# Constant products ahead of TensorE's waits in a twelve-step delta rule, in attentions and at layer ends

## The diff under test

`pe_busy` multiplies the identity by 256 columns of the constants, n times, into the bank that was just opened; the product that follows overwrites the bank. It is called once the bank is free and ahead of the wait for the operands: 8 times in each step of the delta rule (3 ahead of `et` of the first round, 2 and 1 within `e2`, 2 ahead of the second `e2g`), 4 times ahead of the first turn of each attention and once ahead of every second turn of the first 32 units of the attention that has modulation products beside it, 3 times ahead of the first turn of three layer ends, and 6 and 4 times ahead of one turned tile of two norms. At the layer ends the bank is now opened ahead of the wait for the operand.

```diff
--- before.py
+++ after.py
@@ -402,6 +402,11 @@
             if n < len(plan) and plan[n][6] and n not in split_on_pool:
                 dve_split(dve, n, between)
 
+    def pe_busy(pe, ps, n):
+
+        for _ in range(n):
+            pe.e.matmul(ps[:, 0:256], ident, CONST[:, 0:256], start=True, stop=True)
+
     def pe_take(pe, name, k0, kt, n0, n):
         c = taken["pe"]
         taken["pe"] += 1
@@ -675,10 +680,14 @@
             return first_y(pre[1] - 1)[2][:, t, :]
         return ar(1024 * t, 1024)
 
+    late_turns = {(("pre", 5), 4): 6, (("pre", 4), 4): 4}
+
     def pe_turn(pe, pre, t):
         for h in range(2):
             at = (pre, "turned", t, h)
             ps = K.open(pe, at)
+            if h == 0 and (pre, t) in late_turns:
+                pe_busy(pe, ps, late_turns[pre, t])
             pe.wait_ge(*V.of((pre, "xn", t)))
             for k in range(4):
                 done = pe.e.transpose(ps[:, k * P:(k + 1) * P], normed(pre, t)[:, (4 * h + k) * P:(4 * h + k + 1) * P], ident)
@@ -762,9 +771,11 @@
         for h, t in feat_order(tag, tiles):
             if before is not None and (h, t) in before:
                 before[h, t]()
+            ps = K.open(pe, (tag, "turned", t, h))
             if by_tile(tag):
+                if h == 0 and t == 0:
+                    pe_busy(pe, ps, 3)
                 pe.wait_ge(*V.of((tag, "in", t)))
-            ps = K.open(pe, (tag, "turned", t, h))
             for k in range(4):
                 done = pe.e.transpose(ps[:, k * P:(k + 1) * P], y(t, h * 4 + k), ident)
             done.then_inc(*B.put((tag, "turned", t, h)))
@@ -997,6 +1008,10 @@
                 parts = [(K.open(pe, (tag, "turned", n), 5), range(2))]
                 if nk > 256:
                     parts.append((K.open(pe, (tag, "turned high", n), 6), range(2, nk // P)))
+            if n == 0:
+                pe_busy(pe, parts[0][0], 4)
+            elif sides and n < 2 * FH_ and n % 2 == 0:
+                pe_busy(pe, parts[0][0], 1)
             pe.wait_ge(*A.of((tag, "exp", n)))
             for ps, blocks in parts:
                 for j in blocks:
@@ -2443,6 +2458,8 @@
         for hb in range(2):
             at = (D_, "et", n, m, hb)
             ps = K.open(pe, at)
+            if m == 0 and hb == 0:
+                pe_busy(pe, ps, 3)
             pe.wait_ge(*G.of((D_, "C", n, m)))
             pe.wait_ge(*V.of((D_, "y", n, m, hb)))
             pe_strips(pe, by_heads(ps, 32), half(h8(Cc[m]), hb), half(YS[n % 2], hb), at)
@@ -2453,6 +2470,8 @@
         for hb in range(2):
             at = (D_, "e2", n, m, hb)
             ps = K.open(pe, at)
+            if hb == m:
+                pe_busy(pe, ps, 2 - m)
             pe.wait_ge(*A.of((D_, "et", n, m, hb)))
             pe.wait_ge(*V.of((D_, "e", n, m, hb)))
             pe_strips(pe, by_heads(ps, 64), half(h8(VC), hb), PAIR[n % 2][:, :, 4 * hb:4 * hb + 4, :], at)
@@ -2461,6 +2480,8 @@
         for hb in range(2):
             at = (D_, "e2g", n, m, hb)
             ps = K.open(pe, at)
+            if m and hb == 0:
+                pe_busy(pe, ps, 2)
             pe.wait_ge(*V.of((D_, "e2t", n, m, hb)))
             pe_strips(pe, by_heads(ps, 32), half(h8(VC), hb), half(XS[n % 2], hb), at)
```

## The computation

```python
def delta_rule_chunked(q, k, v, g, beta, s0):
    # qc, kc, vc, gch, bc: chunks of 64 tokens of q, k, v, g, beta
    gc = jnp.cumsum(gch, -1)
    decay = jnp.exp(jnp.where(tril, gc[..., :, None] - gc[..., None, :], -jnp.inf))
    m = jnp.where(strict, jnp.einsum('bhncd,bhnsd->bhncs', kb, kc) * decay, 0.0)
    tmat = lax.linalg.triangular_solve(m + eye, jnp.broadcast_to(eye, m.shape), left_side=True,
                                       lower=True, unit_diagonal=True)
    u = jnp.einsum('bhncs,bhnsv->bhncv', tmat, vb)
    w = jnp.einsum('bhncs,bhnsk->bhnck', tmat, kb * jnp.exp(gc)[..., None])
    qk = jnp.einsum('bhncd,bhnsd->bhncs', qc, kc) * decay
...
    def step(s, inp):
        u_i, w_i, qk_i, qd_i, kd_i, gl_i = inp
        v_new = u_i - jnp.einsum('bhck,bhkv->bhcv', w_i, s)
        o_i = jnp.einsum('bhck,bhkv->bhcv', qd_i, s) + jnp.einsum('bhcs,bhsv->bhcv', qk_i, v_new)
        s = s * gl_i[..., None, None] + jnp.einsum('bhck,bhcv->bhkv', kd_i, v_new)
        return s, o_i
```

## The kernel as it stood

| what | value |
|---|---|
| time, median of 3 runs | 3217.43 us (3216.97 to 3218.34) |
| the profiled execution: its time, its span | 3206.94 us, 3205.1 us |
| granted TensorE clock, mean of the span | 0.97 |
| TensorE products busy | 3010.6 us (94%) |
| VectorE busy | 1583.4 us (49%) |
| ScalarE busy | 1196.0 us (37%) |
| GpSimd busy | 253.5 us (8%) |
| TensorE's share of the chain that ended last | 72% |

### Profiler output for the unedited kernel

One profiled execution on the slowest core, in us unless ns is written; L12 is line 12 of the kernel. 1 busy time (PEld: TensorE's weight loads), 2 busy tenths in 40 slices (PEclk: granted clock), 3 DMA queues, 4 the chain that ended last, 5 costly groups with the idle time before them and its releaser, 6 DMA issues.

```text
span 3205.1 us, 54191 instructions
## 1 busy us (share of the span) xinstructions
PE 3010.6 (94%) x23156; PEld 2431.2 (76%) x23156; DVE 1583.4 (49%) x2707; ACT 1196.0 (37%) x2164; POOL 253.5 (8%) x349
## 2 busy tenths in 40 slices
PE   7999998999999999989988999999999988989998
PEld 4767887756877687777766688888887866778886
DVE  3245435345433656767756643333236266653444
ACT  4315435447441455533334452111114245642121
POOL 1010020000001000033330010000000100000000
PEclk9999999999999999988889999999999989999999
DMA  6284222270224622233220014121121350033221
GB/s 226 79 294 150 79 87 80 79 289 28 93 80 168 224 96 69 87 121 115 78 73 27 1 40 106 53 79 61 45 79 53 91 94 26 8 99 106 98 99 66
DMA packets 175497, 306.54 MB, mean 96 GB/s; under 512 B 19718, under 2 KB 41031, under 8 KB 175001
## 3 DMA queue, kind: packets, MB, share of 16 engines
q1 hardware_dynamic: 147440, 278.52, 26.2%
q0 software_dynamic: 4048, 14.02, 1.6%
q10 hardware_dynamic: 23769, 10.55, 1.2%
HBM read 294.90 MB, written 6.80 MB: 94 GB/s over the span
## 4 chain that ended last, share of the span: by engine, by line
PE 72%; DVE 14%; ACT 8%; DMA 3%; issue 2%; POOL 1%; ACTq 0%; DVEq 0%; SPq 0%; POOLq 0%
PE psum L430 18%; PE psum L432 18%; PE psum L431 18%; PE psum L985 3%; PE psum L1004 2%; ACT feat L715 2%; DVE small L1149 2%; PE psum L2430 2%; DVE weights_r L374 2%; PE psum L588 1%; DVE arena L898 1%; DMA weights<-in_w_mod 1%; DVE x_lat L901 1%; PE psum L2420 1%; PE psum L1019 1%
## 5 line engine op out<-in xcount | busy, mean ns | idle before, releaser
L374 DVE TENSOR_TENSOR weights_r<-weights,weights_r 128x2048 fp32r<-128x2048 f32 (+1 forms) x166 | 361.2, 2195 | 499.5 <-ACT weights_r L365 499.3
L430 PE MATMUL psum<-feat_r,weights_r 128*128 128x512 f32 (+1 forms) x1536 | 537.3, 350 | 10.4 <-DVE feat_r L745 4.9
L365 ACT ACTIVATE weights_r<-weights 128x2048 fp32r<-128x2048 f32 (+1 forms) x166 | 302.9, 1845 | 632.2 <-DMA weights<-in_w_ffn_gate 202.8
L430 PE MATMUL psum<-weights_r,feat_r 128*128 128x512 f32 (+2 forms) x1344 | 526.0, 391 | 13.0 <-DVE weights_r L374 8.4
L431 PE MATMUL psum<-feat_r,weights_r 128*128 128x512 f32 (+1 forms) x1536 | 535.2, 348 | 0.0
L432 PE MATMUL psum<-feat_r,weights_r 128*128 128x512 f32 (+1 forms) x1536 | 534.6, 348 | 0.0
L432 PE MATMUL psum<-weights_r,feat_r 128*128 128x512 f32 (+2 forms) x1344 | 519.9, 387 | 0.0
L431 PE MATMUL psum<-weights_r,feat_r 128*128 128x512 f32 (+2 forms) x1344 | 519.5, 387 | 0.0
L430 PEld LDWEIGHTS psum<-feat_r,weights_r 128*128 128x128 f32 x1536 | 292.2, 190 | 55.0 <-issue 5.5
L432 PEld LDWEIGHTS psum<-feat_r,weights_r 128*128 128x128 f32 x1536 | 291.9, 190 | 36.9
L431 PEld LDWEIGHTS psum<-feat_r,weights_r 128*128 128x128 f32 x1536 | 292.2, 190 | 36.3
(11 more groups left out here) (496 smaller groups left out, 4069.0 us busy)
## 6 DMA issues: line engine op xcount, KB each, us to landing
weights<-in_w_mod SPq DMA_DIRECT2D x39, 2048.0 KB, 15.5
weights<-in_gla_w_in SPq DMA_DIRECT2D x24, 1024.0 KB, 7.3
weights<-in_w_ffn_gate SPq DMA_DIRECT2D x20, 1024.0 KB, 7.3
weights<-in_w_ffn_up SPq DMA_DIRECT2D x20, 1024.0 KB, 5.2
weights<-in_w_ffn_down SPq DMA_DIRECT2D x20, 1024.0 KB, 6.5
weights<-in_w_mod SPq DMA_DIRECT2D x36, 512.0 KB, 4.3
weights<-in_fox_w_in SPq DMA_DIRECT2D x16, 1024.0 KB, 6.8
weights<-in_sgu_w_in SPq DMA_DIRECT2D x12, 1024.0 KB, 6.5
```

Of the source, the lines that this page charges most:

```text
L365: act.e.activation(WEI_r[:, s * SLOT + HALF:s * SLOT + HALF + n], WEI_t[:, s * SLOT:s * SLOT + n], ACT.Copy).then_inc(*A.put(("weights", c ...
L374: dve.e.tensor_tensor(WEI_r[:, s * SLOT:s * SLOT + n], WEI_t[:, s * SLOT:s * SLOT + n], WEI_r[:, s * SLOT + HALF:s * SLOT + HALF + n].bitc ...
L430: pe.e.matmul(ps, lh, rh, start=first, stop=False)
```

## Timing with the edit

The kernel now needs 0.6% more time.

| kernel | median us | range us | executions |
|---|---|---|---|
| before | 3217.2 | 3204.4 to 3218.4 | 6 |
| changed | 3235.2 | 3228.5 to 3243.4 | 6 |

The changed kernel is slower: the ratio is 1.006, with a 95% interval of 1.0036 to 1.0084, so about 19 us (12 to 27). The execution profiled after is the longest of the six, 3243.4 us with a span of 3241.6 us; the 36 us between the two traces are more than the medians differ by.

The account below looks back on a forecast made before the run. It took TensorE, busiest and throttled in the delta rule, as the bound: 27 us of clock against 15 us on the path gives 12 us less, plus 3 outside, so 3217 to about 3202 us, 8 times in 10 between 3178 and 3230.

Parts of the forecast that it names:

- The price of a product: Each added product of 256 columns takes about 0.5 us, scaled by columns from sixteen products of 64 columns in 2.00 us.
- The step that failed: Delta rule: of 48 us new products, about 15 us lie on the path; outside it, some 27 us fit the waits.
- The attentions' waits: Ahead of the turned probabilities, 34.6 us of idle, mostly ended by VectorE's maximum or ScalarE's exponential, gives the products room.
- The return of the clock: Delta rule: 60% of 46 us lost clock, 27 us, comes back; outside it about 3 us.
- The 3 us outside: Outside the delta rule, the added products fit the waits and return about 3 us through the clock afterwards.
- The way to the other side: Clock stays low or VectorE's chain bounds the steps, 27 us of products on the path: about 3240 us; slower, chance 0.23.

Follow-up runs that it names:

- e2: Not a run: a code name for strip-product rounds in each delta-rule step (`pe_e2`); the change adds 2 and 1 products within it.
- e2g: Not a run: a code name for strip-product rounds in each delta-rule step (`pe_e2g`); the change adds 2 products ahead of the second.

## Looking back

### Why the prediction was wrong

The prediction was 15 us less, and the kernel became about 19 us slower. The main cause: the added products hide far less than was forecast, and most of their time is paid on the path that sets the end. Each execution's time can be split in two: its span times (1 - granted clock) is the full-speed time that was not granted, and the rest is called work. In the mean, the change adds 55 us of work to 3109 us, and the clock gives back 34 of the 105 us that were not granted before: 21 us net.

**The price of a product was about right, by luck.** It said 0.5 us each: sixteen products of 64 columns in 2.00 us, 0.125 us each, times four for 256 columns. But a product here leaves two records, and the sixteen records of that row (L2540, a loop over eight heads) are eight products, 0.25 us each. By columns that would have made 1.0 us, and the price does not grow by columns either. The two slips cancel. In the changed kernel's timeline the columns are start, length, group; two records of the constants are one product, four are two, six are three:

```profile
1447.60 1.13 PE L408 MATMUL psum<-const 128*128 128x256 f32 x4
1448.66 1.02 PE L2445 MATMUL psum<-feat,weights 32*32 32x64 f32 x57
...
1465.67 1.92 PE L608 MATMUL psum<-weights,cond 128*32 128x512 f32 x16
1467.53 1.56 PE L408 MATMUL psum<-const 128*128 128x256 f32 x6
1469.02 0.74 PE L2445 MATMUL psum<-feat,weights 32*32 32x32 f32 x63
...
1482.21 0.70 PE L408 MATMUL psum<-const 128*128 128x256 f32 x2
1482.84 0.65 PE L2445 MATMUL psum<-feat,weights 32*32 32x64 f32 x32
```

Start to start, one product holds TensorE for 0.63 us, two for 1.06 and three for 1.49: 0.43 us for each, and 0.2 us for each place. Four places in each of twelve steps (3, 2, 1 and 2 products) make about 50 us for the 96 products of the delta rule. The 54 outside make about 26 us by the same reading of their lines. That is an estimate of some 76 us, where the prediction had 75.

**The step that failed is how much of them would hide.** It counted 48 us of new work in the delta rule and 27 us outside, put only 15 us of the 75 on the path, and gave as its reason that waits are longer than the trace records them. Measured, 55 of about 76 us lie on the path. The some 21 us that hid are little more than the recorded idle time that went, 17 us: so the recorded waits were nearly all the room there was. With the delta rule's 96 products alone the work rose by 44 us of their 50, with the 54 outside alone by 18 of their 26. With twice as many products at every place it rose by another 61 us, where 150 more at 0.43 us are about 64.

The trace before already shows why, at the place with the most products: three ahead of the first round of each step. There the strip products start straight behind the modulation products:

```profile
1466.70 1.92 PE L603 MATMUL psum<-weights,cond 128*32 128x512 f32 x16
1468.55 0.74 PE L2430 MATMUL psum<-inverse_odd,weights 32*32 32x32 f32 x63
...
1483.72 2.00 PE L2532 MATMUL psum<-rows 128*128 128x64 f32 x16
1485.64 0.75 PE L2430 MATMUL psum<-feat,weights 32*32 32x32 f32 x64
```

No bracket with idle time stands behind either strip group, ahead of the first round (1468.55) or the second `e2g` (1485.64): the operands were there, and what is put in between moves the strips back: ahead of the first round they start 1.85 us behind the start of the modulation products here, and 3.35 us behind it in the changed kernel's lines above. In the twelve steps such a bracket stands ahead of the first round once, 3.61 us in the second step, and ahead of the second `e2g`'s first strips never. 36 and 24 of the 96 products stand in these two places, and with the 36 alone the work rose by 20 us, their full price of 12 times 1.49 us within its standard error of 3. The prediction added up the idle time of a line whose products stand in twelve places of a step, and did not ask where the idle time was.

**The attentions' waits were misread too.** It took 34.6 us of idle ahead of the turned probabilities for room, and said that VectorE's maximum or ScalarE's exponential ends most of it. In the waits of the two kernels (engine and line, whom it waited for, us in total, times, longest), before:

```profile
PE psum L1004 <- DVE arena L1158: 16.6, 27, 1.0
...
PE psum L2430 <- DVE feat L2792: 7.5, 6, 2.3
PE psum L1004 <- ACT feat L1084: 7.4, 6, 2.4
```

and after, where L1173 is that L1158 and L2813 that L2792:

```profile
PE psum L1019 <- DVE arena L1173: 16.5, 27, 1.0
...
PE psum L2445 <- DVE feat L2813: 0.6, 1, 0.6
...
PE psum L1019 <- ACT feat L1099: 0.2, 1, 0.2
```

Of the attentions' two, only the wait for the exponential (L1084 before is the activation that is L1099 after) went: these 7 us are about the part of the 26 that was hidden. The largest is not the maximum but VectorE's multiplication that finishes an output and frees the bank: it ends inside `K.open`, and the constants are multiplied only behind that, and in those attentions only ahead of the first turn. (The strips' wait for L2792 stands ahead of `e2`, where 24 of the products are: there 7 us of the delta rule's idle time was filled.) In the attention that has a product at every second turn, they stood in the way as well:

```profile
680.65 0.31 PE L996 MATMUL psum<-arena_r 64*128 64x128 f32 x2
680.89 0.70 PE L408 MATMUL psum<-const 128*128 128x256 f32 x2
681.43 0.38 PE L1019 MATMUL psum<-const,x_ctx 128*128 128x128 f32 x2
```

One product takes 0.54 us between the scores and the turn, and no idle time stands in these lines that it could fill.

**The return of the clock was about right in size, and not in place.** It said 27 us in the delta rule and 3 outside, 30 us; 34 us came back over the whole kernel, with a standard error of 5. In the four windows of 100 us that its 27 came from, 46 us were not granted before and 27 after, so 19 came back in these traces, and the delta rule's products alone returned 21 us over the kernel: that the sum is met is in part luck. In the strip stage the mean clock rose from 0.86 to 0.92. The Trainium skill, in "TensorE: Matmul & The Clock Gate", section "What's actually happening", has TensorE throttled by default and activity release the throttle; the runs agree in direction where 96 or 192 products of 256 columns stand in the strip stage (0.92 and 0.96, against 0.86 without), but not with the 36 ahead of the first round alone (0.85). The 3 us outside can't be told from nothing: with these 54 products alone 103 us were not granted against 105, with standard errors of 3 and 2.

**The way to the other side was half named.** It had 27 us of products in front of operands that are already there, with the clock staying low or VectorE's chain setting the step. The first happened, on a larger scale: 44 us in the delta rule. The clock did not stay low, and VectorE was less busy in the longer stage, 182 of 300 us against 184 of 275.

**What stays open.** The parts do not add up. Alone, the delta rule's products and the others cost 23 and 17 us in the mean; together they cost 21. That difference of 19 us has a standard error of 5. How it divides is not settled: the work of the two parts sums to 62 us against 55 together, and the clock's return to 23 against 34, with standard errors of 3 and 6 us. Which stretches are throttled also moves from trace to trace in code that no product was added to (in the first 250 us the clock is 0.98 before and 0.96 after), so one trace per kernel can't settle it. Why the products ahead of the first round alone return no clock, while the 60 in the other three places return 16 us, is open too. The earlier opening of the bank at the layer ends was not measured without the products.

### What to carry to other kernels

Before filling waits on an engine that is busy for nine tenths of the span, look at each place in the timeline and ask whether idle time stands directly ahead of the very instruction that the filling would precede; a line's idle total says nothing about the places, the recorded waits were about all the room there was here, and a wait inside the opening of a buffer can't be filled by what comes behind the opening. Where there is no gap, filling is paid at full price: here 55 of some 76 us of filling were paid for 34 us of clock. Split times by the granted clock of each execution first, since work and clock then show their opposite changes separately.

### What the runs showed of the hardware that was not expected

Some filling returned no clock. With 64 instead of 256 columns in every added product the strip stage had a granted clock of 0.83, against 0.86 without any, while TensorE was busy for 291 of 314 us against 247 of 275. With only the three products ahead of each step's first round it was 0.85, in a stage of 300 us. So work of TensorE that lengthens a stage did not always raise its clock. These are one trace each; in the mean of the executions 114 and 116 us were not granted, against 101 and 105 before. Each of these rises is about two standard errors, so it is not shown that the clock fell; it is shown that it did not come back as with the whole change (71 us).

The same kernel's time moves with the clock alone: before took 3192 us at a mean clock of 0.974 and 3224 us at 0.965, with the work within 2 us in these two executions. Over all 21 of them the work spans 14 us and the time 32.
